# A diffusion trunk layer on eight cores: moved waits, u chunks in halves, a split last residual, and the squares of the down stages summed on VectorE

## The chip, the cores and the metric

One Trainium2 chip, eight cores. The same program runs on each, with its own 1280 tokens; no core talks to another. The time is the device time of the slowest core in microseconds. A core has TensorE (matmuls), ScalarE (activations), VectorE and GpSimd (elementwise), SyncE (here: only starts DMAs), a 2-D memory SBUF of 128 partitions and eight PSUM banks into which TensorE writes. Engines run their own instruction streams and wait for each other by semaphores.

## What is computed

One layer of a diffusion backbone: three sub-layers, each with a norm before and after and a modulation from a condition vector. Cut from the reference:

```
sh, sc, gt = smg(0)
u = rmsnorm(x, ln_pre[0]) * (1.0 + sc) + sh
x = x + 0.5 * gt * rmsnorm(swiglu(u, f1u, f1d), ln_post[0])
sh, sc, gt = smg(1)
u = rmsnorm(x, ln_pre[1]) * (1.0 + sc) + sh
mix_out, k, v = mixer(u, w_in, conv_w, lam_qk, subln_g, w_o, lambda_init, ctx_k, ctx_v)
x = x + gt * rmsnorm(mix_out, ln_post[1])
sh, sc, gt = smg(2)
u = rmsnorm(x, ln_pre[2]) * (1.0 + sc) + sh
x = x + 0.5 * gt * rmsnorm(swiglu(u, f2u, f2d), ln_post[2])
return x, k, v
```

swiglu(u) = (silu(u W_a) * (u W_b)) W_down with D_MODEL = 1024 and D_FF = 2816. mixer projects u to q, k, v of four attention heads and three streams of a gated 3-tap convolution, runs attention with a difference of two softmaxes, and projects both groups together with w_o. k and v are outputs too. rmsnorm needs, for each token, the mean of squares over all 1024 channels.

## The kernel before

Activations lie transposed: channels on the 128 partitions, in 8 chunks, tokens along the free axis, in three blocks of 512, 512 and 256 tokens (BLK, NB). x stays in SBUF in f32. The stages follow each other on TensorE: up(0), out_proj(0) (the first down stage), qkv (the projection stage), conv (the first of four convolution channel groups), attention (with the other groups as fill work), out_proj(1) (the w_o projection), up(2), out_proj(2) (the second down stage).

Sums over channels go over partitions, so TensorE makes them: a chunk is squared on ScalarE (bf16) and multiplied with a matrix of ones, and eight such products add up in one PSUM bank. pre() (L412) does it for the norm ahead of a sub-layer, with squares sqx of x; post() (L418) for the norm behind it, with squares sqy of the output chunk. ScalarE then makes the inverse root with Ln and Exp: rn for pre, rp for post. VectorE makes xn = x * rn (xn_of, L1048), and ScalarE u = xn * acoef + shift (u_of, L767) in bf16; there are two xn buffers, so xn of chunk c waits for u of chunk c-2. After a sub-layer VectorE makes x += y * rp, two operations per chunk (x_of, L1030 and L1022).

A down stage goes through 24 output chunks g (three token blocks times eight channel chunks), each 22 matmuls; chunk g+1 is multiplied while ScalarE squares chunk g into one of two sqy buffers and copies it (L802, L803), and TensorE runs one product with ones behind each chunk. Three PSUM banks rotate, so chunk g waits for the copy of g-3.

An up stage goes through 66 pairs q of matmul groups (a and b); ScalarE takes the Silu of a (L776), VectorE multiplies it with b (L1055). During the first 12 pairs the same engines make squares, rn, xn and u of the second and third token block. Silu and Ln/Exp need different tables on ScalarE. The projection stage is written unit by unit (idx 0 to 23), with the u chunks of later blocks between the units; GpSimd adds the two halves of the rotary embedding (L381), VectorE makes them.

Weights come through a ring in SBUF: GpSimd starts each load in a fixed order once the piece that lay under it is used up (AFTER, L347). Outputs k and v go out of small staging buffers (SyncE, L315, L319); these buffers share their place with the attention's, so VectorE waits for all of these transfers at L1149 to L1152, at the head of conv.

The order of every engine's work is the order of the code; waits are for named events of another engine.

## Time and profile before

| | us |
|---|---|
| median of three runs | 981.34 (980.33 to 982.31) |
| the profiled execution, whole | 978.59 |
| its span, slowest core | 977.0 |
| spans of the eight cores | 972.7 to 977.0 |
| TensorE busy | 883.0 (90%) |
| ScalarE busy | 429.5 (44%) |
| VectorE busy | 329.9 (34%) |
| GpSimd busy | 60.6 (6%) |

The stages of the profiled core, from the windows: up(0) to 253, first down stage to 357, projections to 433, conv to 460, attention to 613, output projection to 663, up(2) to 867, second down stage to 966, tail to 977. The page gives for each engine the busy time of its instructions; for a pipelined TensorE the useful readings are the idle time before an instruction, with its releaser, and the granted clock, which stands in a window as a share of the full clock. In the chain of waits, the DMA of a weight piece or of an output appears with the time from issue to landing.

### The profile page before, as it was taken

The numbers are of one execution on the slowest core, as the hardware profiler recorded it, in microseconds if no ns is written. First come the engines' busy times: TensorE is split into PE (matmuls) and PEld (weight loads), VectorE is DVE, ScalarE is ACT, GpSimd is POOL, SyncE is SP. The second block draws the span as 40 slices with busy tenths as digits, with TensorE's granted clock in tenths as the row PEclk, the third lists the DMA queues.
The fourth block names the chain that finished last, engine by engine and source line by source line (L and its number), as shares of the span: only waits on it lengthen the run. The fifth ranks groups of instructions, "written<-read, shape, count | busy, mean of one in ns | idle before, by whom it ended". The sixth has DMA issues, their size and how long they took to land.

```text
span 977.0 us, 16130 instructions; the slowest of 8 cores (972.7 to 977.0 us)
## 1 busy us (share of the span) xinstructions
PE 883.0 (90%) x5802; PEld 480.8 (49%) x5802; DVE 329.9 (34%) x585; ACT 429.5 (44%) x738; POOL 60.6 (6%) x93
## 2 busy tenths in 40 slices
PE   2299999999999988985999999889999999999995
PEld 0134655555444564452555556344365555554454
DVE  2033221222004347513674654265632222210405
ACT  3166211111125557762898896586541111112332
POOL 2100000000000023310000001000000000000000
PEclk9999999999999999977999997999999999999998
DMA  8992768966801098244220209413047523450203
GB/s 183 170 232 36 117 105 125 159 103 101 136 1 38 9 152 159 86 82 88 39 44 2 44 2 145 72 18 70 1 69 133 101 44 60 80 98 1 87 1 130
DMA packets 19932, 81.14 MB, mean 83 GB/s; under 512 B 4240, under 2 KB 6672, under 8 KB 13072
## 3 DMA queue, kind: packets, MB, share of 16 engines
q0 software_dynamic: 12512, 68.23, 41.7%
q1 hardware_dynamic: 7344, 11.89, 3.5%
q8 instruction: 49, 0.80, 0.3%
q14 instruction: 27, 0.22, 0.1%
HBM read 132.60 MB, written 10.49 MB: 146 GB/s over the span
## 4 chain that ended last, share of the span: by engine, by line
PE 73%; ACT 7%; DMA 7%; DVE 6%; issue 5%; POOL 0%; DVEq 0%; ACTq 0%; SPq 0%; POOLq 0%
PE ps L484 20%; PE ps L437 18%; PE ps L445 17%; PE ps L663 4%; DMA ring<-up 4%; PE ps L632 3%; PE ps L557 3%; PE ps L647 2%; ACT R L767 2%; DMA vout<-R 2%; DVE SC L1048 2%; PE ps L578 1%; DMA ring<-wv 1%; PE ps L418 1%; PE ps L401 1%
## 5 line engine op out<-in xcount | busy, mean ns | idle before, releaser
L484 PE MATMUL ps<-R,ring 128*128 128x512 bf16 (+1 forms) x1248 | 237.7, 346 | 0.0
L437 PE MATMUL ps<-R,ring 128*128 128x512 bf16 (+1 forms) x1056 | 217.4, 346 | 11.5 <-ACT R L767 6.7
L445 PE MATMUL ps<-R,ring 128*128 128x512 bf16 (+1 forms) x1056 | 213.4, 345 | 0.0
L776 ACT ACTIVATE SC<-ps 128x512 f32<-128x512 f32 (+1 forms) x132 | 69.4, 526 | 276.2 <-PE ps L437 268.8
L1055 DVE TENSOR_TENSOR R<-ps,SC 128x512 bf16<-128x512 f32 (+1 forms) x132 | 79.4, 602 | 282.2 <-PE ps L445 260.0
L484 PEld LDWEIGHTS ps<-R,ring 128*128 128x128 bf16 x1248 | 122.3, 98 | 104.0 <-issue 2.0
L437 PEld LDWEIGHTS ps<-R,ring 128*128 128x128 bf16 x1056 | 102.7, 98 | 102.5 <-issue 19.2
L445 PEld LDWEIGHTS ps<-R,ring 128*128 128x128 bf16 x1056 | 103.6, 98 | 88.3 <-issue 2.8
L802 ACT ACTIVATE SC<-ps 128x512 bf16<-128x512 f32 (+1 forms) x72 | 37.9, 526 | 137.0 <-PE ps L484 112.9
L1030 DVE TENSOR_TENSOR SC<-R,SC 128x512 f32<-128x512 f32 (+1 forms) x72 | 42.9, 610 | 145.3 <-ACT SC L738 141.1
L961 ACT ACTIVATE R<-ps,small 128x1024 bf16<-128x1024 f32 x64 | 69.2, 1113 | 11.7 <-PE ps L647 10.3
L663 PE MATMUL ps<-R 128*128 128x129 bf16 x800 | 68.0, 225 | 6.3 <-ACT R L961 3.5
L663 PEld LDWEIGHTS ps<-R 128*128 128x128 bf16 x800 | 53.2, 100 | 29.5 <-issue 20.8
L1048 DVE TENSOR_TENSOR SC<-xTs,SC 128x512 f32<-128x512 f32 (+1 forms) x64 | 41.1, 658 | 44.7 <-ACT SC L747 27.3
L767 ACT ACTIVATE R<-SC,modT,acoef 128x512 bf16<-128x512 f32 (+1 forms) x64 | 44.1, 730 | 7.9 <-DVE SC L1048 7.1
L557 PE MATMUL ps<-R,ring 128*128 128x512 bf16 (+1 forms) x192 | 40.9, 364 | 6.7 <-ACT R L767 6.3
L632 PE MATMUL ps<-R,ring 128*128 128x512 bf16 (+1 forms) x216 | 46.8, 346 | 0.0
L803 ACT ACTIVATE R<-ps,gcoef 128x512 f32<-128x512 f32 (+1 forms) x72 | 44.2, 614 | 0.0
L967 ACT ACTIVATE R<-ps,small 128x512 bf16<-128x512 f32 x64 | 39.5, 686 | 8.2 <-PE ps L647 8.0
L759 ACT ACTIVATE SC<-xTs 128x512 bf16<-128x512 f32 (+1 forms) x72 | 36.6, 555 | 14.1 <-DMA xTs<-xT 8.4
L1022 DVE TENSOR_TENSOR xTs<-xTs,SC 128x512 f32<-128x512 f32 (+1 forms) x72 | 42.0, 596 | 1.0
L647 PE MATMUL ps<-R 64*128 64x512 bf16 (+1 forms) x208 | 40.1, 388 | 0.3 <-ACT SC L926 0.3
(118 smaller groups left out, 532.2 us busy)
## 6 DMA issues: line engine op xcount, KB each, us to landing
ring<-up POOLq DMA_DIRECT2D x22, 1024.0 KB, 15.6
ring<-wmod POOLq DMA_DIRECT2D x18, 1024.0 KB, 15.3
ring<-dn POOLq DMA_DIRECT2D x8, 1408.0 KB, 12.8
xTs<-xT POOLq DMA_DIRECT2D x4, 1024.0 KB, 22.1
yT<-xTs SPq DMA_DIRECT2D x16, 256.0 KB, 2.0
ring<-wc POOLq DMA_DIRECT2D x4, 768.0 KB, 18.6
vout<-R SPq DMA_DIRECT2D x10, 256.0 KB, 3.5
kT<-R SPq DMA_DIRECT2D x8, 256.0 KB, 2.1
```

The lines of the kernel that those rows point to most:

```text
L437: mm = e.matmul(bank(q % 3, NB[b]), lhsT=w[:, k, 128 * mm_:128 * mm_ + 128], rhs=uB[b][:, k, :], start=(k == 0), stop=(k == 7))
L445: mm = e.matmul(bank(3 + q % 3, NB[b]), lhsT=w[:, k, 256 + 128 * mm_:256 + 128 * mm_ + 128], rhs=uB[b][:, k, :], start=(k == 0), stop=(k = ...
L484: mm = e.matmul(bank(g % 3, NB[b]), lhsT=w[:, k, col:col + 128], rhs=rhs[b][:, k, :], start=(k == 0), stop=(k == nk - 1))
L557: mm = e.matmul(bank(g % 3, NB[b]), lhsT=wt[:, k, 128 * h:128 * h + 128], rhs=uB[b][:, k, :], start=(k == 0), stop=(k == 7))
L632: mm = e.matmul(bank(7, NB[b]), lhsT=w[:, k, 128 * typ:128 * typ + 128], rhs=uB[b][:, k, :], start=(k == 0), stop=(k == 7))
L647: mm = e.matmul(bank(2 * (n % 2) + m, NB[b], 256 * cc), lhsT=KT[r0:r0 + 64, h, kc0 + 128 * cc:kc0 + 128 * cc + 128], rhs=QT[r0:r0 + 64, h, ...
L663: mm = e.matmul(bank(4 + i // 3, 129, 129 * (i % 3)), lhsT=PT[:, n % 3, at:at + 128], rhs=Vaug[:, vt + cc, h, 0:129], start=first and open ...
L767: e.activation(out=uB[b][:, c, :], in_=src, func=AF.Identity, bias=modT[:, s, 2 * c + g:2 * c + g + 1], scale=acoef[:, s, 2 * c + g:2 * c ...
L776: e.activation(out=sil[:, q % 2, 0:NB[b]], in_=bank(q % 3, NB[b]), func=AF.Silu).then_inc(AC.sem, AC("silu", s, q))
L961: ex = e.activation(out=PT[:, n % 3, :], in_=ps[:, 1024 * (n % 2):1024 * (n % 2) + 1024], func=AF.Exp, bias=biasAll[:, bcols[0]:bcols[0] + ...
L1048: e.tensor_tensor(out=dst, in0=xT[:, c, lo:hi], in1=rn[:, 0:hi - lo], op=ALU.mult).then_inc(DV.sem, DV("xn", s, b, c))
L1055: e.tensor_tensor(out=hB[b][:, 2 * j + mm_, :], in0=bank(3 + q % 3, NB[b]), in1=sil[:, q % 2, 0:NB[b]], op=ALU.mult).then_inc(DV.sem, DV(" ...
```

## The change

- **Output waits.** VectorE's waits for the k and v transfers move from the head of conv to the head of the attention, behind the convolution's elementwise work of the first group.
- **Down pieces in halves.** The host lays each piece of the down weights out as two halves, one per output chunk. A load over such a piece waits for the last product of the half that it reaches, not of the whole piece.
- **Up stages.** rn and the first four u follow directly on the last squares; for the third block the squares are taken in two fours and the last four products stand between the groups a and b of pair 9. VectorE makes eight xn in a row.
- **Projection stage.** Squares, rn, xn and u of the third block one unit earlier; xn ahead of the rotary work of the unit before.
- **End of the attention.** ScalarE's norm of the last attention unit comes after the third output chunk of the next stage.
- **Output projection.** The odd u of the first block are made on VectorE; the post normaliser of the second block is made at the end.
- **Last residual.** For the third block: chunks 0 to 4 on VectorE in two groups (two operations each), chunks 5 to 7 on GpSimd (two operations), three output transfers for eight, the last one started by ScalarE.
- **Squares.** In both down stages VectorE adds the squares of chunks 0 to 6 of a block in f32, the last sum in bf16; TensorE multiplies this sum and the eighth square with ones: two products for eight. The adds stand between VectorE's residual operations.

```
@@ -78,7 +78,7 @@
-        live = [p for p in live if p not in under] + [(kind, i)]
+        live = [p for p in live if p not in under or p[0] == "dn1" and kind != "wmod"] + [(kind, i)]
...
         sint = [SC[:, 3072:3584], R2[:, 13368:13880]]
+        sqa = SC[:, 0:512]
+        sqab = bf(SC, 512, 768)
         sqx = bf(SC, 3584, 4608).rearrange("p (i t) -> p i t", i=4)
...
+            c0, c1 = LASTX[2]
+            t_ = lastn[2].rearrange("p (k t) -> p k t", t=256)
+            e.wait_ge(AC.sem, AC["rp", 2, 2])
+            e.tensor_tensor(out=t_, in0=ycF[2][:, c0:c1, :], in1=rp[:, 0, 0:256].unsqueeze(1).to_broadcast([128, c1 - c0, 256]),
+                            op=ALU.mult).then_inc(PO.sem, PO("yn", 2))
+            e.wait_ge(PO.sem, PO["yn", 2])
+            e.tensor_tensor(out=xT[:, c0:c1, 1024:1280], in0=xT[:, c0:c1, 1024:1280], in1=t_,
+                            op=ALU.add).then_inc(PO.sem, PO("x", 2))
 
 
...
@@ -413,9 +441,15 @@
                              stop=(c == 7)).then_inc(MM.sem, MM("pre", s, b, c))
 
             def post(s, g):
-                b, m = g // 8, g % 8
+                p, m = g // 8, g % 8
+                n = NB[p]
+                if s != 1 and m < 7:
+                    return
+                if s != 1:
+                    e.wait_ge(DV.sem, DV["sqa", s, p, 6])
+                    e.matmul(bank(3 + p, n), lhsT=ones[:], rhs=sqab[:, 0:n], start=True, stop=False)
                 e.wait_ge(AC.sem, AC["sqy", s, g])
-                e.matmul(bank(3 + b, NB[b]), lhsT=ones[:], rhs=sqy[:, g % 2, 0:NB[b]], start=(m == 0),
+                e.matmul(bank(3 + p, n), lhsT=ones[:], rhs=sqy[:, g % 2, 0:n], start=(m == 0 and s == 1),
                          stop=(m == 7)).then_inc(MM.sem, MM("post", s, g))
 
...
+                                e.wait_ge(DV.sem, DV["u", s, 0, k])
                             else:
                                 e.wait_ge(AC.sem, AC["u", s, b, k])
                         mm = e.matmul(bank(q % 3, NB[b]), lhsT=w[:, k, 128 * mm_:128 * mm_ + 128], rhs=uB[b][:, k, :],
                                       start=(k == 0), stop=(k == 7))
                     mm.then_inc(MM.sem, MM("up", s, q, "a"))
+                    if q == 9:
+                        pre(s, 2, 4, 8)
                     if q >= 3:
                         e.wait_ge(DV.sem, DV["h", s, q - 3])
                     elif s == 2:
@@ -449,8 +485,8 @@
                         MM.name("piece", kind, j)
                     if q in (2, 8):
                         pre(s, 1 + q // 6, 0, 4)
-                    if q in (3, 9):
-                        pre(s, 1 + q // 6, 4, 8)
+                    if q == 3:
+                        pre(s, 1, 4, 8)
                     if mm_ == 1 and b == 2:
                         if s == 0:
...
@@ -777,26 +814,28 @@
                                  func=AF.Silu).then_inc(AC.sem, AC("silu", s, q))
                     if q < 12:
                         nb = 1 + q // 6
-                        if q % 6 == 1:
-                            sqx_of(s, nb, 0, 2)
-                        if q % 6 == 2:
-                            sqx_of(s, nb, 2, 4)
+                        cuts = (0, 2, 4, 8) if (s, nb) == (0, 1) else (0, 4, 8, 8)
+                        if 1 <= q % 6 <= 3:
+                            sqx_of(s, nb, cuts[q % 6 - 1], cuts[q % 6])
                         if q % 6 == 3:
-                            sqx_of(s, nb, 4, 8)
                             rn_of(s, nb)
+                            u_of(s, nb, range(0, 4))
                         if q % 6 == 4:
-                            u_of(s, nb, range(0, 4))
-                        if q % 6 == 5:
                             u_of(s, nb, range(4, 8))
 
             def out_proj(s, yc):
                 e.wait_ge(DV.sem, DV["gcoef", s])
...
                     e.wait_ge(MM.sem, MM["dn", s, g])
-                    if g >= 2:
+                    if g >= 2 and (s == 1 or (g - 2) % 8 == 7):
                         e.wait_ge(MM.sem, MM["post", s, g - 2])
+                    elif g >= 2:
+                        e.wait_ge(DV.sem, DV["sqa", s, (g - 2) // 8, max((g - 2) % 8, 1)])
+                    if g == 0 and s != 1:
+                        e.wait_ge(DV.sem, DV["h", s, NP - 1])
                     if m == 0 and b == 2 and s != 1:
...
@@ -826,6 +865,8 @@
                             rn_of(1, 1)
                             rp_of(0, 2)
                     if s == 1:
+                        if g == 2:
+                            norm(LAST)
                         if g == 8:
...
@@ -836,15 +877,11 @@
                             sqx_of(2, 0, 6, 8)
                         if g == 16:
                             rn_of(2, 0)
+                            e.wait_ge(DV.sem, DV["acoef", 2])
+                        if g in (17, 18, 19, 20):
+                            u_of(2, 0, [2 * g - 34])
+                        if g == 23:
                             rp_of(1, 1)
-                            e.wait_ge(DV.sem, DV["acoef", 2])
-                        if g == 17:
-                            u_of(2, 0, [0])
-                        if g in (18, 19, 20):
-                            u_of(2, 0, [2 * g - 35, 2 * g - 34])
-                        if g == 21:
-                            u_of(2, 0, [7])
-                        if g == 23:
                             rp_of(1, 2)
                     if s == 2 and g % 8 == 0 and g > 0:
...
@@ -894,15 +931,15 @@
                                 u_of(1, 1, [idx - 1])
                             if idx == 7:
                                 u_of(1, 1, [7])
-                            if 5 <= idx <= 12:
-                                sqx_of(1, 2, idx - 5, idx - 4)
-                            if idx == 13:
+                            if 4 <= idx <= 11:
+                                sqx_of(1, 2, idx - 4, idx - 3)
+                            if idx == 12:
                                 rn_of(1, 2)
-                            if idx in (14, 15):
-                                u_of(1, 2, [2 * idx - 28, 2 * idx - 27])
+                            if idx in (13, 14):
+                                u_of(1, 2, [2 * idx - 26, 2 * idx - 25])
+                            if idx == 15:
+                                u_of(1, 2, range(4, 8))
                         v_tile(4 * b + h)
-                        if b == 1 and h == 3:
-                            u_of(1, 2, range(4, 8))
                 for idx in range(16, 24):
                     qk(idx)
...
@@ -976,7 +1013,7 @@
                         exp_step(n)
                     if n in cv_end:
                         conv_evac(cv_end[n])
-                    if n in norm_at:
+                    if n in norm_at and norm_at[n] != LAST:
                         norm(norm_at[n])
 
...
@@ -1033,6 +1072,28 @@
                         add(c - 1)
                 add(cs[-1])
 
+            def sq_sum(s, p, m):
+                n = NB[p]
+                g = 8 * p + m
+                e.wait_ge(AC.sem, AC["sqy", s, g])
+                if m > 1:
+                    e.wait_ge(DV.sem, DV["sqa", s, p, m - 1])
+                elif p > 0:
+                    e.wait_ge(MM.sem, MM["post", s, 8 * p - 1])
+                e.tensor_tensor(out=sqab[:, 0:n] if m == 6 else sqa[:, 0:n], in0=sqy[:, (g - 1) % 2, 0:n] if m == 1 else sqa[:, 0:n],
+                                in1=sqy[:, g % 2, 0:n], op=ALU.add).then_inc(DV.sem, DV("sqa", s, p, m))
+
+            def x_last():
+                e.wait_ge(AC.sem, AC["rp", 2, 2])
+                e.wait_ge(DV.sem, DV["x", 2, 1, 7])
+                for i, (c0, c1) in enumerate(LASTX[0:2]):
+                    t_ = lastn[i].rearrange("p (k t) -> p k t", t=256)
+                    e.tensor_tensor(out=t_, in0=ycF[2][:, c0:c1, :], in1=rp[:, 0, 0:256].unsqueeze(1).to_broadcast([128, c1 - c0, 256]),
+                                    op=ALU.mult).then_inc(DV.sem, DV("yn", 2, 2, i))
+                    x_ = xT[:, c0:c1, 1024:1280]
+                    e.wait_ge(DV.sem, DV["yn", 2, 2, i])
+                    e.tensor_tensor(out=x_, in0=x_, in1=t_, op=ALU.add).then_inc(DV.sem, DV("x", 2, 2, c1 - 1))
+
             def xn_of(s, b, cs):
                 lo, hi = BLK[b]
...
@@ -1109,6 +1170,8 @@
                 for idx in range(16):
                     b, h, w = units[idx]
                     lo, hi = BLK[b]
+                    if idx > 12:
+                        xn_of(1, 2, [2 * idx - 26, 2 * idx - 25])
...
 
             def conv():
-                for i in range(4):
-                    e.wait_ge(d_vout[i], 16 * ((13 - i) // 4))
-                for i in range(3):
-                    e.wait_ge(d_kout[i], 16 * 4)
                 for j in range(NJ0):
...
@@ -1260,6 +1317,10 @@
             def attention():
                 e.wait_ge(DV.sem, DV["conv", NJ0 - 1, 2])
                 lam_ops()
+                for i in range(4):
+                    e.wait_ge(d_vout[i], 16 * ((13 - i) // 4))
+                for i in range(3):
+                    e.wait_ge(d_kout[i], 16 * 4)
                 todo = []
                 for n in range(NT3):
...
             up(2, ycM)
-            for b in range(3):
-                x_of(2, b, range(8), ycF)
+            for m in range(1, 7):
+                sq_sum(2, 0, m)
+            for m in range(1, 7):
+                sq_sum(2, 1, m)
+                x_of(2, 0, [m - 1] if m < 5 else [2 * m - 6, 2 * m - 5], ycF)
+            for m in range(1, 7):
+                sq_sum(2, 2, m)
+                x_of(2, 1, [m - 1] if m < 5 else [2 * m - 6, 2 * m - 5], ycF)
+            x_last()
```

VectorE in conv, before: the last xn of the third block, then the first product of the convolution (L1159) and the two maxima of the score bound.

```order
L1048 TENSOR_TENSOR SC<-xTs,SC 128x256 [waits act_out] x4
L1159 TENSOR_TENSOR SC<-ps,SC 128x512 [waits d_vout0,d_vout1,d_vout2,d_vout3,d_kout0,d_kout1,d_kout2,act_out,mm_done]
L1134 TENSOR_REDUCE small<-ps 128x1 [waits mm_done]
L1135 TENSOR_REDUCE small<-ps 128x1
L1159 TENSOR_TENSOR SC<-ps,SC 128x512 [waits act_out,mm_done]
L1159 TENSOR_TENSOR SC<-ps,SC 128x256 [waits act_out,mm_done]
```

VectorE at the head of the attention, after: the last gate products of conv, the two lambda operations (L1145, L1147) and the first copy out of the attention's banks (L1307).

```order
L1255 TENSOR_TENSOR R<-SC 128x512 [waits dve_out,act_out] x2
L1255 TENSOR_TENSOR R<-SC 128x256 [waits dve_out,act_out]
L1145 TENSOR_TENSOR small<-small 128x1 [waits dve_out,act_out]
L1147 TENSOR_SCALAR small<-small 128x1 [waits dve_out]
L1307 COPY R<-ps 128x387 [waits d_vout0,d_vout1,d_vout2,d_vout3,d_kout0,d_kout1,d_kout2,mm_done]
L1307 COPY R<-ps 128x387
```

The waits on seven DMA semaphores stand at the first attention copy instead of the first conv product.

ScalarE at the end of the attention, before: the last exps (L961), the norm of the last unit (L948, L950), then squares and copies of the first output chunks (L802, L803).

```order
L961 ACTIVATE R<-ps,small 128x1024 x4
L948 ACTIVATE small<-small 128x4
L950 ACTIVATE small<-small 128x4
L802 ACTIVATE SC<-ps 128x512
L803 ACTIVATE R<-ps,gcoef 128x512
L802 ACTIVATE SC<-ps 128x512
L803 ACTIVATE R<-ps,gcoef 128x512
L802 ACTIVATE SC<-ps 128x512
L803 ACTIVATE R<-ps,gcoef 128x512
```

The same place after (L998 exps; L841, L842 squares and copies; L985, L987 the norm).

```order
L998 ACTIVATE R<-ps,small 128x1024 x4
L841 ACTIVATE SC<-ps 128x512
L842 ACTIVATE R<-ps,gcoef 128x512
L841 ACTIVATE SC<-ps 128x512
L842 ACTIVATE R<-ps,gcoef 128x512
L841 ACTIVATE SC<-ps 128x512
L842 ACTIVATE R<-ps,gcoef 128x512
L985 ACTIVATE small<-small 128x4
L987 ACTIVATE small<-small 128x4
L841 ACTIVATE SC<-ps 128x512
```

The norm has moved behind three squares and copies.

ScalarE in the third block of the output projection, before: rn (second of its two operations), rp (L736, L738), squares and copies, u (L767).

```order
L747 ACTIVATE SC<-SC 128x512
L736 ACTIVATE SC<-ps,small 128x512
L738 ACTIVATE SC<-SC 128x512
L802 ACTIVATE SC<-ps 128x256
L803 ACTIVATE R<-ps,gcoef 128x256
L767 ACTIVATE R<-SC,modT,acoef 128x512
L802 ACTIVATE SC<-ps 128x256
L803 ACTIVATE R<-ps,gcoef 128x256
L767 ACTIVATE R<-SC,modT,acoef 128x512 x2
```

After (rn L782, L784; u L804).

```order
L784 ACTIVATE SC<-SC 128x512
L841 ACTIVATE SC<-ps 128x256
L842 ACTIVATE R<-ps,gcoef 128x256
L804 ACTIVATE R<-SC,modT,acoef 128x512
L841 ACTIVATE SC<-ps 128x256
L842 ACTIVATE R<-ps,gcoef 128x256
L804 ACTIVATE R<-SC,modT,acoef 128x512
```

rp is gone from here, and one u stands where two stood.

TensorE in the first down stage, from the products of chunk 7 on (L484 chunk products, L418 products with ones), before:

```order
L484 MATMUL ps<-R,ring 128x512 [waits act_out]
L484 MATMUL ps<-R,ring 128x512 x21
L418 MATMUL ps<-SC,ones 128x512 [waits act_out]
L484 MATMUL ps<-R,ring 128x512 [waits act_out,dve_out]
L484 MATMUL ps<-R,ring 128x512 x21
L418 MATMUL ps<-SC,ones 128x512 [waits act_out]
L484 MATMUL ps<-R,ring 128x512 [waits act_out]
```

After (L521 chunk products; L450 the summed squares, L452 the eighth square):

```order
L521 MATMUL ps<-R,ring 128x512 [waits act_out]
L521 MATMUL ps<-R,ring 128x512 x21
L521 MATMUL ps<-R,ring 128x512 [waits act_out,dve_out]
L521 MATMUL ps<-R,ring 128x512 x21
L450 MATMUL ps<-SC,ones 128x512 [waits dve_out]
L452 MATMUL ps<-SC,ones 128x512 [waits act_out]
L521 MATMUL ps<-R,ring 128x512 [waits act_out]
```

The products with ones between the chunks are gone; two stand behind the first chunk of the next block.

## Rows read from the trace of the kernel before

**Rows 1.** waits of TensorE, whole span: us in total, times, longest

```profile
PE ps L418 <- ACT SC L802: 9.7, 10, 3.7
PE ps L437 <- ACT R L767: 6.7, 17, 0.8
...
PE ps L578 <- DMA ring<-wv: 2.8, 1, 2.8
```

**Rows 2.** chain, timelines, kT's transfers and a window, around conv (start, us, what)

```profile
433.77 17.23 DMA vout<-R
...
452.65 0.26 PE L618 MATMUL ps<-idents,small 128*2 128x128 bf16 x1 [11.16 <-DVE small L1135]
452.84 6.01 PE L610 MATMUL ps<-R,ring 128*128 128x256 bf16 x24
...
464.23 1.36 DVE L1250 COPY R<-ps 128x387 f32<-128x387 f32 x3
...
DMA to landing us min/median/max: 1.7/2.0/12.2
...
452.00:454.00 2.00, 1.35 (x7) 0.93 (x8) 1.10 (x4) 0.00 (x0) 0.00 (x0) 0.50 0.00 0
```

**Rows 3.** window of the second down stage (busy us, count; clock, DMA, GB/s)

```profile
866.00:966.00 100.00, 99.97 (x557) 54.20 (x554) 20.94 (x33) 28.11 (x52) 0.53 (x1) 1.00 0.20 57
```

**Rows 4.** chain of waits, first down stage: products with ones of 512 and 256 columns

```profile
267.65 0.21 PE ps L418
...
347.16 0.11 PE ps L418
```

**Rows 5.** timelines of TensorE and ScalarE, third block of the projections

```profile
416.95 2.54 ACT L767 ACTIVATE R<-SC,modT,acoef 128x256 bf16<-128x256 f32 x4
...
419.63 2.10 PE L557 MATMUL ps<-R,ring 128*128 128x256 bf16 x9 [0.35 <-ACT R L767]
...
421.62 1.87 PE L557 MATMUL ps<-R,ring 128*128 128x256 bf16 x8
...
426.27 1.03 PE L557 MATMUL ps<-R,ring 128*128 128x256 bf16 x8
```

**Rows 6.** timelines of ScalarE and TensorE at the end of the attention

```profile
615.23 0.30 ACT L948 ACTIVATE small<-small 128x4 f32<-128x4 f32 x1 [6.67 <-DVE small L1231]
...
616.50 0.58 PE L418 MATMUL ps<-SC,ones 128*128 128x512 bf16 x1 [3.74 <-ACT SC L802]
616.88 3.34 PE L484 MATMUL ps<-R,ring 128*128 128x512 bf16 x8
```

**Rows 7.** timelines, third block of the output projection; VectorE's u at the start

```profile
658.47 1.54 ACT L767 ACTIVATE R<-SC,modT,acoef 128x512 bf16<-128x512 f32 x2
...
662.94 0.37 PE L418 MATMUL ps<-SC,ones 128*128 128x256 bf16 x1 [0.47 <-ACT SC L802]
...
41.38 1.96 DVE L1307 TENSOR_SCALAR R<-R,acoef,modT 128x512 bf16<-128x512 f32 x4
```

**Rows 8.** window ahead of the value weights' landing (DMA share, GB/s last)

```profile
362.00:364.00 2.00, 0.00 (x0) 0.00 (x0) 2.00 (x4) 1.32 (x3) 1.00 (x1) 0.95 0.98 150
```

**Rows 9.** timeline of ScalarE in the first up stage: a table load

```profile
91.52 1.28 ACT L776 ACT_TABLE_LOAD   x1
```

**Rows 10.** timeline of VectorE at the end; DMA issues (KB each, us to landing)

```profile
968.12 0.76 DVE L1030 TENSOR_TENSOR SC<-R,SC 128x256 f32<-128x256 f32 x2 [6.63 <-ACT SC L738]
...
973.98 0.75 DVE L1022 TENSOR_TENSOR xTs<-xTs,SC 128x256 f32<-128x256 f32 x2
...
yT<-xTs SPq DMA_DIRECT2D x16, 256.0 KB, 2.0
```

**Rows 11.** timelines of GpSimd and VectorE in the projections

```profile
371.53 0.68 DVE L1048 TENSOR_TENSOR SC<-xTs,SC 128x512 f32<-128x512 f32 x1
...
379.81 1.27 POOL L381 TENSOR_TENSOR R<-SC 128x512 bf16<-128x512 f32 x1 [2.16 <-DVE SC L1102]
...
380.19 1.45 DVE L1048 TENSOR_TENSOR SC<-xTs,SC 128x512 f32<-128x512 f32 x1
```

95 lines of the change are left out of this document (65 added, 30 removed).

## The prediction

> **What bounds the kernel now.** I read the table of engines first: TensorE is busy for 90% of the span, so the time is TensorE's instruction stream plus its idle stretches plus the stretches at the lower clock. The waits of TensorE over the whole span come next [rows 1]: they name the few idle places (squares ahead of the products with ones 9.7 us, u chunks of the up stages 6.7 us, one late weight piece 2.8 us); the long one stands in [rows 2]. A timeline around each of them then shows what was late. The windows by stage show that the second down stage has no idle time at all [rows 3]: there only removed matmuls count. A dense TensorE keeps its full clock there (granted 1.00 over 100 us), so I expect no new throttling from closing gaps. All sums below are against the profiled execution (978.59 us, span 977.0, 1.6 us around it); the median of the runs shown, 981.34, is 2.75 us above it, and I carry the gain over unchanged.
>
> **The wait for the value and key outputs (L1149 to L1152, now ahead of the attention).** In conv VectorE waits for the last vout transfer, issued at 433.77 and landed 17.23 us later; TensorE stands for 11.16 us before the small product at 452.65 [rows 2]. That product follows the matmuls that ended at 441.5. The next 24 matmuls take 6.01 us; eight of them are 256 wide and sixteen 512 wide, 4.3 us at the full-clock pace of 0.216 us per 512 columns [rows 4], so some 1.6 us more went to the lower clock after the stand (granted 0.50, the lower of the two levels, from 452 to 454 [rows 2]). Without the wait VectorE's first product can run when TensorE's fourth unit is done, before 441, so the whole chain up to the first copy of the attention (464.23) moves forward by 11.2 + 1.6 = 12.8 us, to 451.4. There the moved wait stands now, and vout lands at 451.0: hidden, by only 0.4 us. ScalarE has its own wait for the key outputs ahead of the first exp; all are issued before vout's last, and the slowest landing is 12.2 us [rows 2], so at 446 at the latest, before the first exp (447.5, its 460.37 less 12.8). Queued behind the moved wait are the copy that frees three PSUM banks and, through it, TensorE's third value product. Value taken 12.4; bounds 7 (vout 6 us later, below) and 12.8.
> The Trainium skill, "DMA: Bandwidth & Descriptors", section "Queues, rings and completion order", says that each DMA engine takes turns between queues packet by packet. That fits a small output taking 12 to 17 us beside the weight stream, and by that rule it doesn't matter for vout that the next weight piece is now issued some 12 us earlier until its own turns are done.
>
> **u of the third block in the projection stage.** Before, TensorE reaches the third block at 413.7 and crawls: single matmuls behind u chunks until 419.6, then 9 matmuls in 2.10 us, and 8 of 256 columns in 1.87 us, against 1.03 us for the same eight at 426.27 [rows 5]. The row normaliser (13 to 12), the u chunks (two each at 13 and 14, four at 15) and VectorE's xn ahead of its rope work all move forward by about one unit. Before, the last four u end at 419.5 [rows 5]; stepping ScalarE unit by unit through the new order, I estimate 414.9, 4.6 us earlier. Of the slow stretch behind it, three groups of eight at 1.87 instead of 1.03 us, 2.5 us of low clock go too, and ScalarE, which must then keep pace with TensorE, gives back 0.8: 6.3 us. Bounds: 3.4 (only the u waits of the block) and 7.5 (full clock, no waits).
>
> **Norm of the last attention unit after three output chunks.** ScalarE waits 6.67 us for VectorE's sum of squares before it touches the first output chunk; TensorE stands 3.74 us and then runs the next eight matmuls in 3.34 us [rows 6], against 8 x 0.216 = 1.73. Moved behind chunk 2, the norm runs at 616.0; its turn on TensorE is due at 620.7 and ready at 618.2. TensorE stopped at 616.50 - 3.74 = 612.76; the chunk that ended at 620.2 then ends at 612.76 + 0.22 + 1.73 = 614.7: 5.5 us. Bounds 3.7 and 5.5.
>
> **Third block of the output projection.** ScalarE does two u chunks (1.54 us) beside each output chunk of 1 us [rows 7], and the last square holds TensorE to 662.94. Now four of eight u go to VectorE (0.49 us each, [rows 7]) and the 1.3 us of the second post normaliser leave this stretch. VectorE's pair is then xn, xn, u: 0.68 + 0.68 + 0.49 = 1.85 us; the last u of ScalarE ends at 658.4, then three squares and copies of 0.65 us: last square 660.0. Gain 2.8; bounds 0.5 and 3.5.
>
> **Squares summed on VectorE.** A product with ones costs 0.21 us at 512 columns and 0.11 at 256 [rows 4]. Per down stage 24 become 6, so 12 x 0.216 + 6 x 0.108 = 3.24 us. The sum (0.69 us, 0.42 for 256) lies on VectorE, which is busy 20.9 of 100 us there [rows 3]; ScalarE's next square waits only for the sum before the last, one chunk (22 x 0.216 = 4.75 us) away. Second down stage: 3.2. First down stage: about 0.4 goes back, since the four products over x after chunk 10 wait for the same ScalarE chain as before, and 0.6 goes back because the value weights are late anyway: 2.3. Bounds per stage 1.5 and 3.3.
>
> **Halves of the down pieces.** The key and value weights are issued one chunk (2.5 us) earlier. TensorE waits 2.8 us for the value weights [rows 1], but the DMA engines are at 0.98 busy until they land [rows 8]: bandwidth, not issue. I take 0, bounds 0 and 2.7.
>
> **Up stages.** u chunks 0 to 3 now come before the Silu and its table load. A table load is 1.28 us [rows 9]. For the third block (rn one unit earlier) all u are ready about 2 us sooner and its wait (1.2 of the 6.7 us) goes, with 0.25 for the four products put between two matmul groups. For the second block of the first up stage the load now falls between u 3 and u 4, and I find the last u 0.35 us later. First stage +1.0, second (which also loses part of a wait on x) +1.7. Bounds for both 0.5 and 4.
>
> **Last residual.** Before, 16 operations from 968.12 to 974.73, each chunk's output following at once [rows 10]. Now VectorE does chunks 0 to 4 in four operations, GpSimd chunks 5 to 7 in two. GpSimd needs 1.27 us for 512 elements, so 1.9 for 768, 3.9 for two. But while GpSimd works, a VectorE operation with two SBUF inputs hardly advances: 1.45 us instead of 0.68 [rows 11]. So the two add up: 3.9 + (0.69 + 0.69 + 0.95 + 0.95) + gaps, less what slips in: end about 7.4 us after the start, against 6.6; and the last transfer carries 384 KB, not 128; 256 KB land in 2.0 us [rows 10], I estimate 2.5. Loss 1.3 us; bounds: gain 1.8 (no contention), loss 2.
> The Trainium skill, "SBUF — State Buffer", section "SBUF: two separate sides", states that the port pair shared by VectorE and GpSimd is locked for a whole instruction, also against a VectorE operation with two SBUF inputs. By that rule the split gives nothing; without it the tail would gain 1.8 us. The trace agrees (1.45 against 0.68).
>
> **Sum.** 12.4 + 6.3 + 5.5 + 2.8 + 3.2 + 2.3 + 0 + 1.0 + 1.7 - 1.3 = 33.9 us. 981.34 - 33.9 = 947.4 us.
>
> **Rivals.**
> (a) The vout wait only moves: the next weight piece, issued about 12.5 us earlier, is one more 1024 KB transfer in front of outputs that already need 17.23 us. At the stretch's rate that is up to 6 us; the first attention copy, and TensorE behind it, wait for it. For it: only 0.4 us of slack. Against: vout has most of its turns behind it by 448. Time 953.
> (b) ScalarE is the bound at the third block of the projection: the crawl goes but ScalarE has the same instructions to do before the last value tile, 3.4 instead of 6.3, and the output block yields 1 instead of 2.8: 952. For it: ScalarE keeps every instruction. Against: it is one group of four u that moves ahead, and before it ScalarE waited for VectorE, not the other way round.
> (c) No contention at the end and the value weights earlier: 947.4 - 3.1 - 2.7 = 942. For it: GpSimd's rows come from one kind of operation. Against: [rows 8, 11].
> (d) Slower: the sums on VectorE bind the down stages. Place: ScalarE's square of chunk g waits for sum g-2, which is queued behind the residual operations of the block before (1.4 us per x chunk, two chunks and a sum 3.2 us per 256-column output chunk of 2.4 us). It decides once each of the 48 chunks is held by more than 33.9 / 48 = 0.7 us; then the time is above 981. For it: in the last block the pace 3.2 exceeds 2.4 for two chunks. Against: the queue empties each block, and VectorE is idle for 79 of 100 us [rows 3].
>
> **How the numbers follow.** Forecast 0.68, (a) 0.12, (b) 0.12, (c) 0.06, (d) 0.02. The forecast's own range is 943 to 952; (a) and (b) reach to 953, and with two of the smaller terms at their low ends 957; (c) reaches to 942. Range 941 to 957. A change of 0.2% (2 us) is what a measurement can tell from none: faster 0.97, same 0.01, slower 0.02.
>
> **What would show it.** VectorE's first product of conv near TensorE's fourth unit, with no DMA wait, and a wait of under 1 us at the first attention copy; if that wait is several us, (a). No clock below 1.0 between the projection and the first exp. The third block's first chunk without single waits. TensorE's wait at the first output chunk gone, and the norm after chunk 2. Six products with ones per down stage, chunks following at 4.75 us with no wait on sums. The value weights' wait still near 3 us. In the tail, VectorE operations stretched or held back while GpSimd works, and the last add later after the last matmul than before. The forecast is wrong if the saved microseconds turn up as new waits before the attention, or if the tail is shorter.

## The result and the profile after

| | before | after |
|---|---|---|
| median of the runs, us | 981.34 (980.33 to 982.31, 3 runs) | 950.75 (949.15 to 953.97, 4 runs) |
| profiled execution, its span (core 6 in both) | 978.59, 977.0 | 950.50, 948.7 |
| spans of the eight cores in it | 972.7 to 977.0, mean 974.9 | 938.6 to 948.7, mean 944.5 |

The ratio is 0.9693 with a 95% interval of 0.9659 to 0.9726: faster, by 30.1 us on the means of the runs (27 to 33). One more run of the kernel before took 1090.37 us in a slower state of the chip; such runs, there and in the experiments, stand in no median and no ratio. The prediction said 947.4, 33.9 us faster, with a range of 941 to 957: the time lies in the range, 3.4 us above the value.

Where the time went, read off TensorE's timelines from the first instruction of one stage to the first of the next (us). Every core does the same work, so the means over eight cores stand beside core 6, the slowest in both traces:

| stage | before, mean (lowest to highest) | after, core 6 | kernels with this part unchanged, mean (lowest to highest) | predicted gain | gain, by the means |
|---|---|---|---|---|---|
| up to the first up matmul | 45.5 (45.3-45.8) | 46.9 | 45.9 (44.6-46.9) | 0 | -0.4 |
| first up stage | 208.0 (207.2-209.5) | 207.8 | 207.7 (205.7-210.0) | 1.0 | 0.3 |
| first down stage | 104.3 | 100.7 | 100.7 (100.5-102.5) | 2.9 | 3.6 |
| projections | 74.2 (73.7-75.5) | 68.3 | 68.6 (65.7-71.9) | 6.3 less 0.6 | 5.6 |
| conv up to the first scores | 26.6 (25.0-28.0) | 14.3 | 14.3 | 12.4 | 12.3 |
| attention, up to its last turn but one | 127.8 | 128.0 | 128.2 (128.0-132.0) | 0 | -0.4 |
| from there to the first output chunk | 20.8 (19.1-21.7) | 25.0 | 23.3 (19.5-25.5) | 0 | -2.5 |
| output projection | 53.9 (53.7-54.3) | 46.5 | 46.5 (46.4-48.8) | 5.5 and 2.8 | 7.4 |
| second up stage | 203.2 (203.0-203.3) | 202.8 | 202.1 (200.3-203.3) | 1.7 | 1.1 |
| second down stage | 100.4 | 97.2 | 97.2 | 3.2 | 3.2 |
| behind the last matmul | 10.2 | 11.3 | 11.4 (11.3-12.4) | -1.3 | -1.2 |

The column of unchanged kernels takes the changed kernel together with those experiments below that leave the stage's own instructions and their places as they are; where it shows one number, the cores agree within 0.1 us. The 2.9 of the first down stage are 2.3 and the 0.6 that the prediction gave back behind it. The predicted gains sum to 33.9, the last column to 29.0; its means are good to 0.2 us on the side of the change, and before there are eight cores of one execution. One row was not foreseen at all: the end of the attention is slower. In the changed kernel's own profiled execution it takes 22.4 us on the mean of its eight cores, 1.6 more than before and not 2.5; the 23.3 are 64 cores of eight kernels.

TensorE's waits after the change, the longest over the whole span (us in total, times, longest), which answer to [rows 1]:

```profile
PE ps L471 <- ACT R L804: 5.3, 9, 2.0
PE ps L452 <- ACT SC L841: 4.3, 8, 0.7
...
PE ps L615 <- DMA ring<-wv: 3.5, 1, 3.5
PE ps L700 <- issue: 2.8, 1, 2.8
```

The 9.7 us for squares are down to 4.3 and the longest from 3.7 to 0.7; the value weights' wait did not go; a new line has appeared, 2.8 us ahead of an attention product (L700) for which the profile names no releaser ("issue"). Conv and the first copy of the attention, timelines of TensorE and VectorE and the issue of the last vout (the number at its end is us to landing), beside [rows 2]:

```profile
430.43 1.89 PE L647 MATMUL ps<-R,ring 128*128 128x512 bf16 x8
432.25 0.22 PE L655 MATMUL ps<-idents,small 128*2 128x128 bf16 x1
432.40 4.50 PE L647 MATMUL ps<-R,ring 128*128 128x256 bf16 x24
...
442.71 1.36 DVE L1307 COPY R<-ps 128x387 f32<-128x387 f32 x3 [0.43 <-PE ps L684]
443.42 1.04 PE L700 MATMUL ps<-R 128*128 128x129 bf16 x8 [0.92 <-DVE R L1307]
...
vout<-R SPq DMA_DIRECT2D x1, 256.0 KB, 17.6
```

The 11.16 us stand is gone, and the 24 matmuls behind it take 4.50 us instead of 6.01. The last vout was issued at 424.6 and landed 17.6 us later, at 442.2; the first copy, which waits for it, starts at 442.7, and TensorE's third value product stands 0.92 us where it stood 0.49 before. The 0.43 us ahead of the copy are not the transfer: they are the same to the hundredth on all eight cores, whose copies start between 438.0 and 442.9, and the profile names TensorE and not vout. The likely reading, not tested, is that VectorE needs them to pass its seven added waits.

The third block of the projections (TensorE's timeline), beside [rows 5]:

```profile
410.52 0.27 PE L594 MATMUL ps<-R,ring 128*128 128x256 bf16 x1 [0.16 <-ACT R L804]
411.64 0.27 PE L594 MATMUL ps<-R,ring 128*128 128x256 bf16 x1 [0.85 <-ACT R L804]
412.13 1.27 PE L594 MATMUL ps<-R,ring 128*128 128x256 bf16 x9 [0.22 <-ACT R L804]
...
413.78 1.03 PE L594 MATMUL ps<-R,ring 128*128 128x256 bf16 x8
```

Three short waits are left of the crawl, and the group behind them runs at 1.03 us, the full-clock duration of [rows 5], at once. The output projection (TensorE; then VectorE, ScalarE and TensorE in its third block), beside [rows 6, 7]:

```profile
590.93 3.40 PE L521 MATMUL ps<-R,ring 128*128 128x512 bf16 x15
594.17 0.38 PE L452 MATMUL ps<-SC,ones 128*128 128x512 bf16 x1
594.38 1.89 PE L521 MATMUL ps<-R,ring 128*128 128x512 bf16 x8
...
627.41 1.29 DVE L1113 TENSOR_TENSOR SC<-xTs,SC 128x512 f32<-128x512 f32 x2 [5.64 <-ACT SC L784]
628.82 0.55 DVE L1395 TENSOR_SCALAR R<-SC,acoef,modT 128x512 bf16<-128x512 f32 x1
629.28 1.29 DVE L1113 TENSOR_TENSOR SC<-xTs,SC 128x512 f32<-128x512 f32 x2
...
630.06 0.81 ACT L804 ACTIVATE R<-SC,modT,acoef 128x512 bf16<-128x512 f32 x1 [0.41 <-DVE SC L1113]
...
631.28 0.27 PE L452 MATMUL ps<-SC,ones 128*128 128x256 bf16 x1 [0.54 <-ACT SC L841]
```

No stand at the first product with ones. In the third block VectorE begins its pair every 1.87 us (627.41, 629.28), ScalarE waits 0.41 us for VectorE's product, and TensorE 0.5 to 0.7 us per output chunk for the square.

The tail (GpSimd and VectorE), beside [rows 10, 11]:

```profile
938.63 1.79 POOL L410 TENSOR_TENSOR SC<-R,SC 128x768 f32<-128x768 f32 x1 [97.21 <-ACT SC L775]
938.66 2.32 DVE L1091 TENSOR_TENSOR SC<-R,SC 128x512 f32<-128x512 f32 x1 [0.77 <-ACT SC L775]
940.57 2.06 POOL L413 TENSOR_TENSOR xTs<-xTs,SC 128x768 f32<-128x768 f32 x1
941.08 2.10 DVE L1095 TENSOR_TENSOR xTs<-xTs,SC 128x512 f32<-128x512 f32 x1
...
943.11 0.94 DVE L1091 TENSOR_TENSOR SC<-R,SC 128x768 f32<-128x768 f32 x1
944.16 0.96 DVE L1095 TENSOR_TENSOR xTs<-xTs,SC 128x768 f32<-128x768 f32 x1
```

VectorE's 512 wide operations take 2.32 and 2.10 us beside GpSimd's, and as soon as GpSimd is done a 768 wide one takes 0.94.

### The profile page after: what moved, and what is told of

Read it like the earlier page. It is cut to its first block, busy times and chain, and to the rows that moved or that the text cites. A ratio compares the mean times of both kernels' runs of the same rounds, so it can differ in the third digit from the quotient of the medians.

```text
span 948.7 us, 16039 instructions; the slowest of 8 cores (938.6 to 948.7 us)
## 1 busy us (share of the span) xinstructions
PE 860.2 (91%) x5677; PEld 474.6 (50%) x5766; DVE 351.4 (37%) x613; ACT 427.0 (45%) x734; POOL 64.4 (7%) x95
## 4 chain that ended last, share of the span: by engine, by line
PE 77%; ACT 8%; DMA 6%; issue 4%; DVE 4%; POOL 0%; ACTq 0%; DVEq 0%; POOLq 0%
PE ps L521 22%; PE ps L471 18%; PE ps L481 18%; PE ps L700 5%; DMA ring<-up 4%; PE ps L669 3%; PE ps L684 3%; DVE SC L1113 2%; PE ps L594 2%; ACT R L804 2%; DMA ring<-wv 2%; ACT R L998 2%; PE ps L429 1%; PE ps L615 1%; PE ps L440 1%
## 5 line engine op out<-in xcount | busy, mean ns | idle before, releaser
L521 PE MATMUL ps<-R,ring 128*128 128x512 bf16 (+1 forms) x1230 | 228.9, 343 | 1.0
L471 PE MATMUL ps<-R,ring 128*128 128x512 bf16 (+1 forms) x1026 | 213.1, 346 | 14.6 <-DMA ring<-up 7.0
L481 PE MATMUL ps<-R,ring 128*128 128x512 bf16 (+1 forms) x1046 | 214.1, 347 | 0.5
L521 PEld LDWEIGHTS ps<-R,ring 128*128 128x128 bf16 x1248 | 121.6, 98 | 103.3 <-issue 0.2
L471 PEld LDWEIGHTS ps<-R,ring 128*128 128x128 bf16 x1056 | 103.2, 98 | 103.9 <-issue 20.7
L841 ACT ACTIVATE SC<-ps 128x512 bf16<-128x512 f32 (+1 forms) x72 | 37.7, 523 | 130.6 <-PE ps L521 123.4
L700 PE MATMUL ps<-R 128*128 128x129 bf16 x800 | 67.7, 224 | 10.3 <-ACT R L998 3.6
L998 ACT ACTIVATE R<-ps,small 128x1024 bf16<-128x1024 f32 x64 | 69.2, 1112 | 14.8 <-PE ps L684 13.4
L700 PEld LDWEIGHTS ps<-R 128*128 128x128 bf16 x800 | 52.8, 99 | 33.7 <-issue 25.2
L1083 DVE TENSOR_TENSOR SC<-SC 128x512 f32<-128x512 f32 (+5 forms) x36 | 21.7, 603 | 114.1 <-ACT SC L841 114.1
L1113 DVE TENSOR_TENSOR SC<-xTs,SC 128x512 f32<-128x512 f32 (+1 forms) x64 | 40.4, 649 | 24.3 <-ACT SC L784 12.3
L1069 DVE TENSOR_TENSOR SC<-R,SC 128x512 f32<-128x512 f32 (+1 forms) x64 | 38.5, 623 | 21.2 <-ACT SC L775 19.6
L804 ACT ACTIVATE R<-SC,modT,acoef 128x512 bf16<-128x512 f32 (+1 forms) x60 | 41.1, 724 | 11.8 <-DVE SC L1113 11.2
L669 PE MATMUL ps<-R,ring 128*128 128x512 bf16 (+1 forms) x198 | 42.7, 342 | 2.9 <-issue 2.5
L842 ACT ACTIVATE R<-ps,gcoef 128x512 f32<-128x512 f32 (+1 forms) x72 | 44.0, 611 | 0.0
L594 PE MATMUL ps<-R,ring 128*128 128x512 bf16 (+1 forms) x189 | 37.3, 342 | 4.4 <-ACT R L804 4.0
## 6 DMA issues: line engine op xcount, KB each, us to landing
ring<-dn POOLq DMA_DIRECT2D x8, 1408.0 KB, 11.4
ring<-wc POOLq DMA_DIRECT2D x4, 768.0 KB, 19.1
```

The source lines that it names most:

```text
L471: mm = e.matmul(bank(q % 3, NB[b]), lhsT=w[:, k, 128 * mm_:128 * mm_ + 128], rhs=uB[b][:, k, :], start=(k == 0), stop=(k == 7))
L481: mm = e.matmul(bank(3 + q % 3, NB[b]), lhsT=w[:, k, 256 + 128 * mm_:256 + 128 * mm_ + 128], rhs=uB[b][:, k, :], start=(k == 0), stop=(k = ...
L521: mm = e.matmul(bank(g % 3, n), lhsT=w[:, k, col:col + 128], rhs=rhs[b][:, k, :], start=(k == 0), stop=(k == nk - 1))
L594: mm = e.matmul(bank(g % 3, NB[b]), lhsT=wt[:, k, 128 * h:128 * h + 128], rhs=uB[b][:, k, :], start=(k == 0), stop=(k == 7))
L669: mm = e.matmul(bank(7, NB[b]), lhsT=w[:, k, 128 * typ:128 * typ + 128], rhs=uB[b][:, k, :], start=(k == 0), stop=(k == 7))
L700: mm = e.matmul(bank(4 + i // 3, 129, 129 * (i % 3)), lhsT=PT[:, n % 3, at:at + 128], rhs=Vaug[:, vt + cc, h, 0:129], start=first and open ...
```

## Experiments on the parts that were predicted

My theory after the result: the parts do what the prediction says, within a microsecond each, and the shortfall sits in the end of the attention and in the spread between cores. The rival: one or two parts are worth clearly less than foreseen. Each kernel below undoes one part of the change (or, once, does one part alone), and is read by the stage that the edit touches, since the stages of all eight cores repeat far better than the time of the slowest.

**Only the moved wait, on the kernel before.**

```diff
 def conv():
-    for i in range(4):
-        e.wait_ge(d_vout[i], 16 * ((13 - i) // 4))
-    for i in range(3):
-        e.wait_ge(d_kout[i], 16 * 4)
 ...
 def attention():
     lam_ops()
+    (the same waits)
```

> The kernel before with nothing but the waits for the value and key outputs moved ahead of the attention. Predicted worth 12.4 us (bounds 7 and 12.8). The stretch from the conv's first matmul to the first score product is 25.0 to 28.0 us before, 14.30 in every kernel with the moved wait. Theory: it becomes 14.30 on all cores, and the time is 968 to 969. Rival (the change needs its earlier squares or down stage for that, or outputs arrive in time only there): VectorE or TensorE stands at the first attention copy and the gain is below 10. TensorE's stream of instructions is that of the kernel before, so a second test rides along: if the stand near the end of the attention belongs to the place in the stream, no core shows it here, and the last stretch of the attention stays at 19 to 22 us.

Measured: 969.60 us (967.43 to 972.57) beside 980.91 for the kernel before on the same chip, ratio 0.9886 (0.9858 to 0.9914): the gain is clear of the noise, though under 2%, and the time lies 0.6 us above the 968 to 969 expected. Conv takes 14.30 us on all cores, 12.3 less on the mean. The first copy starts behind a short wait:

```profile
454.37 1.36 DVE L1246 COPY R<-ps 128x387 f32<-128x387 f32 x3 [0.43 <-issue]
```

The attention up to its last turn but one is 128.7 us on the mean against 127.8: the part gives back 0.9 of the 12.3 there, and the output projection was 54.7 against 53.9. Over the whole kernel 11.2 us arrive (8.4 to 13.9). The theory holds for the stage. No core shows the stand near the end of the attention, whose last stretch is 19.1 to 21.5 us.

**The old order of the third block of the projections.**

```diff
-    if 4 <= idx <= 11:
-        sqx_of(1, 2, idx - 4, idx - 3)
-    if idx == 12:
-        rn_of(1, 2)
+    if 5 <= idx <= 12:
+        sqx_of(1, 2, idx - 5, idx - 4)
+    if idx == 13:
+        rn_of(1, 2)
     ... (u chunks, VectorE's products and pre(1, 2, 4, 8) as before)
```

> The changed kernel with the third block of the projection stage ordered as before: squares over x one unit later, normaliser behind unit 13, u chunks at 14, 15 and behind the last value tile, VectorE's products behind its rope work. Predicted worth 6.3 us (bounds 3.4 and 7.5). The projection stage (first projection matmul to the first of the conv) is 66 to 71.5 us in kernels with the new order and 73.7 to 75.5 before. Theory (the order is worth 5 to 6 us in the stage's last third, by waits and by the slower clock behind them; the rest of the difference between cores is the value weights' wait and the clock early in the stage): the stretch from the third block's first matmul to the conv is 19 us against 14, the stage 72 to 76. Rival (most of the gain came with the down stage that ends earlier and has its normaliser ready): the stage stays below 71 on most cores.

Measured: 958.48 us (957.42 to 959.70), ratio 0.9777 (0.9763 to 0.9792). The stage is 72.6 to 76.6 us, mean 74.9, 6.3 us more than the 68.6 of the kernels with the new order. TensorE at the start of the block on core 6:

```profile
407.81 0.86 PE L594 MATMUL ps<-R,ring 128*128 128x256 bf16 x2 [1.64 <-ACT R L804]
409.76 0.37 PE L594 MATMUL ps<-R,ring 128*128 128x256 bf16 x1 [1.08 <-ACT R L804]
410.49 0.86 PE L594 MATMUL ps<-R,ring 128*128 128x256 bf16 x2 [0.36 <-ACT R L804]
411.71 2.09 PE L594 MATMUL ps<-R,ring 128*128 128x256 bf16 x9 [0.36 <-ACT R L804]
413.70 1.87 PE L594 MATMUL ps<-R,ring 128*128 128x256 bf16 x8
415.46 1.87 PE L594 MATMUL ps<-R,ring 128*128 128x256 bf16 x8
```

3.4 us of waits and the slow groups of [rows 5] (1.87 and 2.09 us) are back together: both terms of the 6.3 us, as worked out.

**The norm back ahead of the first output chunk.**

```diff
-if n in norm_at and norm_at[n] != LAST:
+if n in norm_at:
     norm(norm_at[n])
 ...
-    if g == 2:
-        norm(LAST)
```

> The changed kernel with the last attention unit's norm back ahead of the first output chunk. Predicted worth 5.5 us (bounds 3.7 and 5.5): 3.7 of standing and 1.6 to 1.8 of slower clock behind it. The output projection stage is 46.5 us on nearly all cores of the changed kernel and 53.7 to 54.3 before. Theory: it becomes 51.9, with a wait of 3.7 us before the first product with ones. Rival (without the clock's part): 50.2. The third block's part of the stage does not move.

Measured: 960.49 us (956.27 to 961.56), ratio 0.9789 (0.9765 to 0.9814). The output projection is 51.7 us on the mean (50.4 on two cores, 51.9 to 52.9 on the others) against 46.5: 5.2 us. TensorE on core 6:

```profile
592.22 0.38 PE L452 MATMUL ps<-SC,ones 128*128 128x512 bf16 x1 [3.74 <-ACT SC L841]
592.44 3.02 PE L521 MATMUL ps<-R,ring 128*128 128x512 bf16 x8
```

The 3.74 us are those of [rows 6] to the last digit. On six cores part of the stage ran at the lower clock (granted 0.63 from 592 to 596 on core 6) and the part costs 5.4 to 6.4; on the two others, 4 and 5, no part of the stage did and it costs 3.9. The prediction's bounds were 3.7 and 5.5, so the highest core lies clearly above them.

**All u chunks of the second up stage's first block on ScalarE again.**

```diff
-    if g in (17, 18, 19, 20):
-        u_of(2, 0, [2 * g - 34])
+    if g == 17:
+        u_of(2, 0, [0])
+    if g in (18, 19, 20):
+        u_of(2, 0, [2 * g - 35, 2 * g - 34])
+    if g == 21:
+        u_of(2, 0, [7])
     ... (rp_of(1, 1) back at g == 16, VectorE's tensor_scalar left out)
```

> The changed kernel with all eight u chunks of the second up stage's first block on ScalarE again, and the second post normaliser back at chunk 16. Predicted worth of the split 2.8 us (bounds 0.5 and 3.5). Between the two kernels the output projection stage went from 53.9 to 46.5 us, 7.4, which leaves 1.9 to 2.2 for this edit if the norm is worth 5.3 to 5.5. Theory (ScalarE with two u chunks per output chunk is the bound there; now it has one, and TensorE still waits 0.5 to 0.7 us per chunk for its square, 3.6 us in all): the stage is 48.5 us. Rival (the split is worth the 2.8 us foreseen, and the norm less): 49.3. Rival (ScalarE isn't the bound): 46.5 to 47.

Measured: 953.12 us (952.58 to 956.07), ratio 0.9732 (0.9712 to 0.9753). The stage is 48.1 us on every core, 1.6 more than 46.5 and 0.4 less than expected. The rivals at 49.3 and at 46.5 to 47 fall. ScalarE in its third block, core 4:

```profile
631.52 1.52 ACT L804 ACTIVATE R<-SC,modT,acoef 128x512 bf16<-128x512 f32 x2
632.93 0.39 ACT L841 ACTIVATE SC<-ps 128x256 bf16<-128x256 f32 x1
633.19 0.49 ACT L842 ACTIVATE R<-ps,gcoef 128x256 f32<-128x256 f32 x1
633.55 1.53 ACT L804 ACTIVATE R<-SC,modT,acoef 128x512 bf16<-128x512 f32 x2
```

ScalarE needs 2.03 us per output chunk here and never waits; with the split VectorE needs 1.87 per pair of u. So the bound changed engines, and four pairs gain only about 0.6 us (4 x 0.16, an estimate). The rest of the 1.6 us would be the second post normaliser, 1.3 us of ScalarE's work that this edit puts back at chunk 16; no run separates the two.

**A product with ones for every chunk again.**

```diff
-    if s != 1 and m < 7:
-        return
-    if s != 1:
-        e.wait_ge(DV.sem, DV["sqa", s, p, 6])
-        e.matmul(bank(3 + p, n), lhsT=ones[:], rhs=sqab[:, 0:n], start=True, stop=False)
     e.wait_ge(AC.sem, AC["sqy", s, g])
     e.matmul(bank(3 + p, n), lhsT=ones[:], rhs=sqy[:, g % 2, 0:n], start=(m == 0), stop=(m == 7))
     ... (VectorE's adds left out, ScalarE waits for the products again)
```

> The changed kernel with the sums on VectorE left out and a product with ones for every chunk, as before the change, in both down stages; the order of everything else stays. Predicted worth: 3.2 us in the second down stage, 2.3 in the first. Measured between the two kernels: 3.24 in the second (100.40 to 97.16, the same on all cores) and 3.6 in the first (104.3 to 100.7). Theory (the removed products are all of it: 12 of 512 and 6 of 256 columns, 3.24 us per stage, and the products over x after chunk 10 do not give 0.4 back): the second stage is 100.4 us, the first 103.9, the time about 957.5. Rival (0.3 us or more of the first stage comes from the earlier square chain, and the rest of the stage hides part): the first stage is 103.0 to 103.5.

Measured: 958.72 us (952.14 to 959.13), ratio 0.9764 (0.9730 to 0.9797). The second down stage is 100.4 us on all cores (3.25 more), the first 103.8 (3.1 more). The theory holds for both. But the end of the attention became shorter, 19.7 us on the mean against 23.3, though nothing was edited there; this is taken up below. All stage times here are those of the profiled execution, 952.14 us, with 947.4 us on the mean of its cores; the three others took 958.55 to 959.13 us, with 950.5. What made them 3 us longer has no trace.

**The weights behind the first down stage wait for whole pieces.**

```diff
-    if p[0] == "dn1":
-        mid = PLACE[p] + 2816
-        e.wait_ge(MM.sem, MM["dn", 0, 16 + 2 * p[1] + (lo + PCOLS[kind] > mid)])
-    else:
-        e.wait_ge(MM.sem, MM[("piece",) + p])
+    e.wait_ge(MM.sem, MM[("piece",) + p])
```

> The changed kernel with the weights behind the first down stage waiting for whole down pieces again and not for halves. Predicted worth 0 (bounds 0 and 2.7). In the changed kernel and its variants TensorE waits 0 to 3.6 us for the value weights, from core to core. Theory (bandwidth decides: the DMA engines are busy without a gap until they land): the wait is 3 to 4 us on most cores and the projection stage is longer by less than 1 us on the mean of the cores. Rival (the half chunk counts): the wait grows by 2 us or more on every core, to 5 to 6, and the stage with it.

Measured: 951.61 us (951.07 to 951.99), ratio 0.9699 (0.9680 to 0.9718). The wait for the value weights is 2.7 to 3.7 us on the eight cores; in the changed kernel it was 0 to 3.7. The stage is 69.0 us on the mean against 68.6. The rival of 5 to 6 us falls: the earlier issue is worth at most 0.4 us, less than the cores differ. On core 1 of this kernel the first copy of the attention waits 0.89 us and the profile names vout: the small slack of the moved wait is real.

**The old order of the up stages.**

```diff
-    if q % 6 == 3:
-        rn_of(s, nb)
-        u_of(s, nb, range(0, 4))
-    if q % 6 == 4:
-        u_of(s, nb, range(4, 8))
+    if q % 6 == 3:
+        sqx_of(s, nb, 4, 8)
+        rn_of(s, nb)
+    if q % 6 == 4:
+        u_of(s, nb, range(0, 4))
+    if q % 6 == 5:
+        u_of(s, nb, range(4, 8))
     ... (residual in parts of 3, 3, 2; pre and xn as before)
```

> The changed kernel with the two up stages ordered as before the change (squares in parts of 2, 2, 4 behind the Silu, u chunks one unit later, residual in parts of 3, 3, 2). Predicted worth of the new order: 1.0 us in the first and 1.7 us in the second up stage; measured between the two kernels on core 6: 0.0 and 0.33, over all cores -2.6 to +2.6 us from core to core. Theory (the new order takes away about 1 us of waits in each up stage, and the loss at a lower granted clock hides or doubles it): waits for u chunks come back, about 1 us per stage at equal clock, and the time is 951 to 953. Rival (the new order itself brings TensorE's clock down at its short idle places): the up stages get shorter or stay equal, 949 to 951.

Measured: 955.35 us (953.41 to 955.68), ratio 0.9744 (0.9725 to 0.9764). The kernel measured beside it with nothing but the old tail took 950.69, with 1.1 us less of tail; the 3.6 us that are left are more than the two stages explain, and the 951 to 953 expected were missed. The second up stage is 203.1 us on the mean against 202.1, the first 208.5 against 207.7, where cores differ by 4 us in any kernel. So the new order is worth 1.0 us in the second stage (foreseen 1.7), and for the first 0.7 is inside the spread. Why it isn't 1.7 shows in the changed kernel, on ScalarE and TensorE in the second block of the second up stage:

```profile
658.09 1.52 ACT L804 ACTIVATE R<-SC,modT,acoef 128x512 bf16<-128x512 f32 x2 [0.96 <-DVE SC L1113]
659.79 1.52 ACT L804 ACTIVATE R<-SC,modT,acoef 128x512 bf16<-128x512 f32 x2 [0.18 <-DVE SC L1113]
661.33 1.28 ACT L813 ACT_TABLE_LOAD   x1
...
664.07 0.38 PE L471 MATMUL ps<-R,ring 128*128 128x512 bf16 x1 [1.99 <-ACT R L804]
```

The table load now stands between u 3 and u 4, and TensorE waits 1.99 us for u 4 in one piece and 2.7 us in this block; before it waited 2.1 us there, in four small pieces. The third block's waits fell from 1.1 to 0.2 us.

## Experiments on the tail

**As before: sixteen operations on VectorE, each chunk sent at once.**

```diff
-    x_last()
+    x_of(2, 2, range(8), ycF)
     ... (GpSimd's two operations and the three grouped outputs left out)
```

> The changed kernel with the last residual as before: sixteen operations of 256 columns on VectorE, each chunk's output issued at once, nothing on GpSimd. In the changed kernel the stretch from TensorE's last matmul to the end is 11.3 us on each core, before it was 10.1 to 10.2. Theory (the grouping over two engines costs 1.2 us, most of it in the bigger last transfer, since VectorE ends 6.5 us after its start in both): this stretch goes back to 10.2 and the time to 949.5. Rival (the longer tail comes from what lies ahead of it, the sums and squares): it stays at 11.3. All stretches ahead of the tail are those of the changed kernel and serve as a second and third sample of them: if the 2.84 us in which TensorE stood on core 6 near the end of the attention, with no wait that the profile shows, is chance, it turns up on other cores by other amounts; if it belongs to the order of the instructions, most cores show it at the same place again.

Measured: 950.69 us, ratio 0.9700 (0.9681 to 0.9719). The stretch behind the last matmul is 10.1 to 10.2 us on all cores: the theory holds, the new tail costs 1.1 us. The time of the slowest core doesn't show it (949.5 was expected). The loss is in the transfers, not in the engines: the work takes 6.5 us from the first operation to the last in the new tail and 6.6 in the old one, but from its end to the end of the program 3.6 us pass in the changed kernel and 2.3 in the kernel before.

**All three groups on VectorE.**

```diff
-    for i, (c0, c1) in enumerate(LASTX[0:2]):
+    for i, (c0, c1) in enumerate(LASTX):
     ... (GpSimd's two operations left out, the last output waits for VectorE)
```

> The changed kernel with all three groups of the last residual on VectorE (two, three and three chunks) and none on GpSimd, outputs issued as in the changed kernel. Theory (VectorE and GpSimd hold each other up: VectorE's 512 wide operations took 2.32 and 2.10 us beside GpSimd's against 0.69 alone): two of 0.69 and four of 0.95 us, 5.2 us and the gaps, 5.6 us from the first to the last against 6.5, so the stretch after the last matmul is 10.4 us against 11.3. Rival (no such contention, the 2.32 and 2.10 us have another cause such as the broadcast operand): VectorE's work rises from 6.5 to about 9 us and the stretch to 13.5.

Measured: 948.62 us (947.08 to 950.75), ratio 0.9676 (0.9657 to 0.9695). VectorE's operations:

```profile
940.59 0.69 DVE L1083 TENSOR_TENSOR SC<-R,SC 128x512 f32<-128x512 f32 x1 [0.77 <-ACT SC L767]
941.38 0.69 DVE L1087 TENSOR_TENSOR xTs<-xTs,SC 128x512 f32<-128x512 f32 x1
941.99 0.95 DVE L1083 TENSOR_TENSOR SC<-R,SC 128x768 f32<-128x768 f32 x1
...
944.98 0.96 DVE L1087 TENSOR_TENSOR xTs<-xTs,SC 128x768 f32<-128x768 f32 x1
```

The same operations that took 2.32 and 2.10 us take 0.69 and 0.69, with the same operands: it was GpSimd's work beside them, not the broadcast. One engine with all of the work is done after 5.35 us (940.59 to 945.94), two engines needed 6.5; the stretch is 9.6 us instead of 11.3, 0.8 less than the 10.4 expected. The rival (13.5) falls.

## Experiments on the stand at the end of the attention

**64 small products at the start of TensorE's work**, where it waits for its inputs; they change nothing but the place of all later instructions in TensorE's stream.

```diff
+    for i in range(64):
+        e.matmul(bank(5, 2), lhsT=ones[:], rhs=ones[:, 0:2], start=True, stop=True, skip_group_check=True)
     pre(0, 0, 0, 8)
     mod(0, 0, 4)
```

> The changed kernel with 64 products of ones with ones into a bank not in use yet, 2 columns each, ahead of TensorE's first real work, where it waits for its inputs; the result is not touched. They move all of TensorE's later instructions by 128 places in its stream. On core 6 TensorE stood 2.84 us (cores 0, 2, 3, 4: 1.42, 1.42, 1.97, 0.51) behind the second group of modulation products in the attention, waiting for nothing that the profile shows, just when the weight stream starts again, and a 16 KB transfer of the instruction queue ran then. Theory (TensorE's instructions come late there, since the fetch of the next block stands behind the weight stream just where it uses up 64 of them per us): the stand goes or moves to another place, and the stretch from the last-but-one turn of the attention to the first output chunk, 22 to 25 us on these cores, shortens to 19.5 to 22. Rival (it belongs to the work at that place, a wait the profile doesn't show, or to chance): the stand stays behind the same products.

The stand in the changed kernel on core 6, and the transfer of the instruction queue beside the weight stream from 571 to 573 (packets, MB, share of the engines):

```profile
570.41 0.95 PE L429 MATMUL ps<-silc,ring 128*128 128x2 bf16 x32
574.20 1.02 PE L700 MATMUL ps<-R 128*128 128x129 bf16 x8 [2.84 <-issue]
...
q0 software_dynamic: 43, 0.35, 86.9%
q8 instruction: 1, 0.02, 3.0%
```

And with the 64 products, core 0:

```profile
574.50 0.38 PE L429 MATMUL ps<-silc,ring 128*128 128x2 bf16 x9
576.30 0.73 PE L429 MATMUL ps<-silc,ring 128*128 128x2 bf16 x23 [1.43 <-issue]
```

Measured: 949.80 us (948.80 to 951.51), ratio 0.9695 (0.9677 to 0.9712). The stand went away from behind the second modulation group on all cores and turned up after 9 of the 32 products of the fourth, on three cores, with 1.43, 0.77 and 0.33 us. Nothing in the program waits in the middle of such a group, so it can't be a wait for another engine. The last stretch of the attention is 20.7 us on the mean against 23.3, as expected. In the changed kernel and the seven others with as many TensorE instructions ahead of the place, 45 of 64 cores stand behind the same second group, for 1.4 to 3.4 us; two more show a 0.51 us stand 253 instructions later. In the kernel before and in the one with the moved wait alone, whose streams hold 18 more products with ones ahead of the place, none of 16 cores stands; with the products with ones restored in the changed kernel, two of eight do, for 0.5 and 0.8 us, at a third place. The places fit a period of 256: counted in TensorE's products, loads and waits of the trace, the stands come 0 and 253 instructions behind the second group in the changed kernel, 125 with the 64 products (128 instructions more ahead), and 199 with the products with ones restored (18 products, loads and waits, 54 more ahead). A few records are missing from a trace.

**Two kernels for the best version and the position**: the last residual on VectorE in groups of three, three and two, and 64 or 96 small products.

```diff
-    LASTX = [(0, 2), (2, 5), (5, 8)]
+    LASTX = [(0, 3), (3, 6), (6, 8)]
```

> The changed kernel with two edits: the last residual on VectorE alone in groups of three, three and two chunks (so that the last transfer carries 256 KB), and the 64 small products at the start that move TensorE's later instructions by 128 places. From the runs: the stretch after the last matmul was 9.6 us with groups of two, three and three on VectorE, the smaller last transfer should make it 9.1; the last stretch of the attention was 20.7 on the mean with the 64 products, 23.3 without. Expected 946 to 947.5 against 950.7. Rival (the gain drowns in the spread between cores, since the slowest sets the time): 948 to 950.

> As the kernel with the 64 products and the last residual on VectorE, but with 96 small products, 192 places. With 64 the stand moved on by 61 products with their loads, into the middle of the fourth modulation group, where no wait for another engine can be. If TensorE's instructions come in blocks of 256, as 49 transfers of 16 KB for TensorE's 11,443 counted and its uncounted instructions suggest, 192 places put the block's edge 64 places behind the place of the changed kernel, in the third modulation group (behind some 22 of its 32 products), and the one before it ahead of the first group. Theory: a stand there, on some cores, shorter than 2.8 us or none. Rival (blocks are not what counts): a stand at another place. The time is 946 to 948 if it stays short, 949 to 951 if it is as in the changed kernel.

Measured: with 64 products 947.25 us (945.84 to 949.02), ratio 0.9657 (0.9638 to 0.9676); with 96 products 951.64 us (950.96 to 951.97), ratio 0.9700 (0.9683 to 0.9717), on the same chip. The first is in the range expected. The stretch behind the last matmul is 9.2 us in both. They differ by 32 products of two columns, and by where TensorE stands (the means of all cores in all runs are 940.5 and 944.4 us; the end of the attention is 2.4 of the 3.9); with 96, on core 1:

```profile
576.82 0.65 PE L421 MATMUL ps<-silc,ring 128*128 128x2 bf16 x20
580.63 0.46 PE L421 MATMUL ps<-silc,ring 128*128 128x2 bf16 x12 [3.15 <-issue]
```

The stand comes after 20 products of the third group, 61 instructions behind the second group, where blocks of 256 instructions put an edge (22 products expected), on all eight cores, for 0.6 to 3.2 us. That it would be short was wrong: the last stretch of the attention is 23.0 us here and 20.5 with 64. The position rule holds for every kernel above; the length of the stand is not predicted by it. The time with 96 lies above the range expected for a short stand, 946 to 948, and 0.6 us above the 949 to 951 of a long one.

What stands behind it: the instruction queue moves 49 packets of 16 KB, and TensorE's 12,484 loads, products and waits in the trace make 48.8 blocks of 256. On core 1 of the changed kernel, which doesn't stand, the packet ahead of the place ran at 565.2 with the weight stream off:

```profile
q8 instruction: 1, 0.02, 7.9%
```

(the instruction queue on core 1 from 564.5 to 566, the only packet then). On core 6 it ran in the stream, from 571.66 to 572.64, after TensorE had stopped at 571.36, and TensorE went on at 574.20, 1.56 us behind the packet's end. The same reading on all 64 cores of the changed kernel and its seven relatives gives a rule: on the 45 that stand, TensorE goes on 1.4 to 1.7 us behind the end of this packet, whether the stand is 1.4 or 3.4 us long. Ten more stop there for 0.9 to 1.2 us and go on 1.0 to 1.7 us behind it; the profile puts these waits down to ScalarE. On the nine that pass without a stop, the packet had ended at least 2.6 us before. So in these traces the length of the stand is the lateness of the packet, and its place is that of the next block.

At this place TensorE works through 64 loads and products in 0.95 us, just as the weights restart. The Trainium skill, "Runtime: NRT & Kernel Launch", section "Instruction fetch mechanics", says that each engine's sequencer fetches its instructions over a DMA queue in 16 KiB blocks of 256, mostly hidden. The packets and the places agree with that, and so does "mostly": a core has 49 packets and at most one stand without a named releaser. That one costs up to 3.4 us. Why the packet runs so late on some cores and not on others is open; so is why a denser stretch of modulation products in the first up stage shows no such stand.

## Why the prediction was right or wrong

- The moved wait, 12.4: 12.3 in conv, and 0.3 (changed kernel) to 0.9 us (alone) come back in the attention. The small slack was real: vout landed at 442.2 on core 6, when VectorE was ready for the copy at 442.3. Rival (a) did not come.
- Third block of the projections, 6.3: 6.3 by its experiment, and the reason (waits plus the slow groups behind) stands in the rows. Rival (b) falls here; its other half, 1 us instead of 2.8 in the output block, came nearer to what was measured there than the forecast did.
- Norm of the last unit, 5.5: 5.2 on the mean, 3.9 to 6.4 on single cores, depending on how much lower clock follows the stand.
- Third block of the output projection, 2.8: 1.6. The failed step is "the last u of ScalarE ends at 658.4": VectorE's pair costs 1.87 us per chunk as worked out (1.85), but ScalarE's chunk waits 0.41 us for it every time, and the difference to the 2.03 us per chunk of ScalarE alone is only 0.16. Norm and split together gave 7.4 of 8.3 between the two kernels, and 6.8 by their two experiments.
- Sums, second down stage 3.2: 3.25. First, 2.3: 3.1 by its experiment, 3.6 between the two kernels. The step that 0.4 goes back at the products over x after chunk 10 is wrong: 0.1 does. The 0.6 at the value weights can't be told from the cores' spread.
- Halves, 0: 0 within 0.4.
- Up stages, 1.0 and 1.7: not to be told from 0 in the first, 1.0 in the second. The failed step is the second block of the second up stage: the prediction counts a loss from the table load between u 3 and u 4 ("the last u 0.35 us later") only in the first up stage, but the load falls there in the second too, and TensorE waits 2.7 us there instead of 2.1, 1.99 of them in one piece for u 4.
- Last residual, -1.3: -1.1, and here the number is luck. The contention of [rows 11] came (2.32 and 2.10 us for 0.69), but the engines' work ended 6.5 us after its start, not 7.4, so the 0.8 us of loss that the sum takes from it were 0. What the sum puts at 0.5 us, the larger last transfer, is the whole loss: 1.3 us more from the last operation to the end of the program.
- The step that failed most is one that wasn't in the sum: TensorE's stream itself. Taking 18 products with ones out of the first down stage moved the edges of its instruction blocks, and one of them now falls where the weight stream restarts under a dense run of small products. The end of the attention went from 20.8 to 23.3 us on the mean, 2.5 us. The stands make 1.5 of these on the mean of the 64 cores; the rest is not taken apart (the stretch holds 8.7 us of lower clock on the mean against 7.2 before, where six of eight cores have it without any stand). The sums on VectorE are worth 6.4 us in their own stages; what they lose elsewhere is less sure, since by the means of all runs and cores the kernel without them is 5.5 us slower (949.8 against 944.3, measured at different times).
- The shortfall, by the table's last column against the predicted one, 4.9 us: 2.5 at the end of the attention, 1.3 in the up stages, 0.9 in the output projection, 0.4 before the first up matmul and 0.4 in the attention, less 0.7 gained in the first down stage. That is by the mean of the cores. The changed kernel's own four runs did better than its relatives: the mean of their cores is 944.3 us against 975.5 in 16 runs of the kernel before beside the experiments, 31.2 less.
- The second thing not in the sum: the time is the slowest of eight cores. Its span stands 5.0 us above the mean of the cores in the changed kernel's runs (4.2, 8.0, 3.9 and 3.9, so one run makes much of it) and 3.2 in those of the kernel before (3.2 to 5.7 in the experiments). The likely reason, argued from the table and not tested, is that stages that differ from core to core differ more than before: the projections 65.7 to 71.9 us against 73.7 to 75.5, the end of the attention 19.5 to 25.5 against 19.1 to 21.7 (but dozens of cores against eight, which alone widens a range). So of 31.2 us on the mean of the cores about 29 to 30 reach the time: 30.1 measured, with an interval of 27 to 33.

## What to carry to other kernels

Price each part by the stage it touches: a wait that ends in a stand of TensorE costs the stand plus the slower clock behind it, where one follows; in both places where the prediction counted the two together, undoing the edit brought them back within 0.3 us of it. When work is shared between two engines, compare the new bound with the old one per unit of work; the gain is only their difference, and for VectorE and GpSimd on two SBUF operands it may be negative. Where the time is the slowest of several cores, look at the mean and the spread apart. Where a term comes out right, look at its parts too: the tail's did by two errors.

## What I had not expected of the hardware

- TensorE can stand 0.5 to 3.4 us with nothing to wait for, at a place fixed by the number of its instructions ahead, with a period of 256: with 128 and with 192 more ahead, the stand came some 128 and 64 places later, in the middle of a group of products. It ends 1.4 to 1.7 us behind a 16 KB packet of the instruction queue. Two versions that differ by 32 products of two columns at an idle place measured 951.64 and 947.25 us.
- VectorE alone did the whole last residual in 5.35 us; VectorE and GpSimd together took 6.5. The version with it on VectorE and the 64 small products, 947.25 us (ratio to before 0.9657), is the fastest that was run; the changed kernel's ratio is 0.9693, and the two intervals overlap a little (0.9638 to 0.9676, 0.9659 to 0.9726).
- On the two cores of the norm experiment without the slower clock the same stand of TensorE cost 3.9 us instead of 5.4 or more: whether the clock falls behind a stand of 3.74 us differs between cores of one run.
